# Weight chunks of a DMA-heavy encoder layer, read as two half rows of 4 KB per partition

## The chip, the cores and the metric

The kernel runs on all 8 NeuronCores of one Trainium2 chip, as one program started on every core. The metric is the time on the device of the slowest core, in microseconds. The chip has two dies of four cores; each core has its own engines (TensorE, VectorE, ScalarE, GpSimd, SyncE), its own SBUF and 16 DMA engines, which bring data from the device memory.

## The reference

One encoder layer for 256 tokens of width 2048: a combined projection, three token mixers that are gated and merged, and a feed-forward part in which every token picks its experts (8 heads, 16 of 16,384 experts each).

```python
z = x @ w_in                                   # 2048 x 17920
a_gate_in, a_x, d_q, d_k, d_v, m_q, g = split_columns(z, IN_SPLITS)
xc = centred_depthwise_conv(a_x, conv_w, conv_b)
h = rg_lru_direction(xc, ..., False) + rg_lru_direction(xc, ..., True)
br_a = gelu(a_gate_in) * h                     # branch A: recurrent unit
br_d = diff_attention(q, k, v, lam, lam_init, diff_subln)       # branch B
br_m = memory_attention(m_q, mk, mv)           # branch C, mkv = mem @ w_mem_kv
gates = sigmoid(g + b_gate)
merged = gates0 * (br_a @ w_branch_lru) + gates1 * (br_d @ w_branch_diff) + gates2 * (br_m @ w_branch_mem)
x = layer_norm(alpha * x + merged @ w_out)
y = peer_ffn(x, peer_w_q, sub_keys, peer_u, peer_v)   # top experts' rows of u and v, 128 per token
x = layer_norm(alpha * x + y)
```

## The kernel before

Each core owns 32 of the 256 tokens and computes their whole output; cores exchange nothing. So every core reads all weights, in f32, from its own copy of the inputs. All matmuls take f32.

The weights come in 248 chunks. A chunk is one transfer of SyncE's queue (`load`, L318) into one of `RAW` = 13 slots of SBUF, `raw[0]` to `raw[12]`, each 128 partitions by 2048 f32 (`UNIT`, 8 KB a partition). 216 chunks fill a slot (1 MB); the 16 of `mk` and the 16 of `mv` are 1536 wide (6 KB a partition, 768 KB). In device memory a chunk is one block, partition after partition, so a partition's row is 8 KB (or 6 KB) in one piece, and the rows of a chunk follow each other. The host lays them out so in `blocks`, `quarters` and, for `w_mk`, in the dictionary `weights`.

`chunk_order` writes the order by hand. First 64 chunks of `mq`, `a` and `g` lie between the 16 wide chunks `ax`, then `q`, `mk`, `lru` and `mv` lie between the 16 wide chunks `k`, then follow the rest of `g`, then `v`, `mem`, `diff`, `out` and `wq`. A wide chunk (`ax`, `k`) is the stationary operand of 16 matmuls over all 256 tokens (L936); the other chunks move past the 32 own tokens in four matmuls of 512 columns, or three for `mk` (L970).

SyncE issues the chunks in this order. Ahead of chunk m it waits until TensorE has finished chunk m - 13 (`pe_done`), whose slot it reuses. Between the chunks it issues `xT` (2 MB), `memr` (2 MB), `skT` (1 MB) and eight pieces of `lru_w` (512 KB each, rows of 4 KB, L329), some behind a wait of their own (L329 for the gate matmuls, L333 for the recurrent unit, L337). TensorE waits for a chunk's landing (`raw_in`) and works through the same order. Four chunks make a result group, which ScalarE copies from PSUM, TensorE folds and turns (L981), and VectorE takes.

Behind the last chunk `wq`, VectorE picks the experts, and GpSimd gathers 32 times 128 rows of `u` and of `v`, rows of 8 KB, on its own queue into the same 13 slots (L428). VectorE multiplies each `u` slot with the tokens (L911), TensorE sums the `v` slots (L1157).

Of the kernel before, what the change touches and what calls it, by code (L numbers as in the profile page):

```python
# [21 lines left out]
P = 128  # L22
CORES = 8
D = 2048
TOK = 256
OWN = TOK // CORES
KT = D // P
KQ = 4
WIDE = 512
UNIT = KQ * WIDE  # L30
MEM = 256
MEM_HEADS, MEM_DIM = 4, 384
MEM_W = MEM_HEADS * MEM_DIM
MB = MEM_W // P
MC = MEM_DIM // P
# [19 lines left out]
RAW = 13  # L55
# [112 lines left out]
def layer(nc, t_in, out):  # L168
    ctx = ExitStack()
    with ctx:  # L170
        def sb(name, shape, dt=f32, stack=ctx):
            return stack.enter_context(nc.sbuf_tensor(name, shape, dt))

        def sem(name):
            return ctx.enter_context(nc.semaphore(name))
# [10 lines left out]
        raw = [sb(f"raw{s}", [P, UNIT]) for s in range(RAW)]  # L186
# [64 lines left out]
        raw_in = [sem(f"raw_in{s}") for s in range(RAW)]  # L251
# [38 lines left out]
        def chunk_width(m):  # L290
            return MC * WIDE if ORDER[m][0] == "mk" else KQ * MEM_DIM if ORDER[m][0] == "mv" else UNIT
# [18 lines left out]
        @block.sync  # L310
        def _(sp_):
            def load(m):
                fam, g, j = ORDER[m]
                if m >= RAW:

                    sp_.wait_ge(pe_done, m - RAW + 1)
                w = chunk_width(m)
                sp_.dma_start(raw[m % RAW][:, 0:w], t_in["w_" + fam][g, j]).then_inc(raw_in[m % RAW], 16)  # L318

            sp_.dma_start(xoT[:, :, :], t_in["xoT"]).then_inc(xo_in, 16)  # L320
            for m in range(NCH):
                if m == 3:
                    sp_.dma_start(xT[:, :, :], t_in["xT"]).then_inc(xall_in, 16)
                if m in LRU_LOAD:
                    r = LRU_LOAD[m]
                    if r >= 2:

                        sp_.wait_ge(lru_mm, 2 * (r - 1))
                    sp_.dma_start(lru_w[:, r % 2, :], t_in["lru_w"][r]).then_inc(lru_in, 16)  # L329
                if m == MEM_LOAD:  # L330

                    sp_.wait_ge(summed, KT // 2)
                    sp_.dma_start(rows_[:, :, :].rearrange("p b d -> p (b d)"), t_in["memr"]).then_inc(memr_in, 16)  # L333
                if m == KEY_LOAD:

                    sp_.wait_ge(pe_done, V_END + 1)
                    sp_.dma_start(skT[:, :, :], t_in["skT"]).then_inc(sk_in, 16)  # L337
                load(m)

            sp_.wait_ge(x1_made, 2)  # L340
            sp_.dma_start(out, yn[:, :]).then_inc(out_done, 16)
            sp_.wait_ge(out_done, 16)
# [893 lines left out]
```

## Time and profile before

| | |
|---|---|
| median of 3 runs | 1011.7 us (1007.3 to 1015.93) |
| profiled execution | 1015.53 us, span of its slowest core 1013.7 us |
| spans of the 8 cores | 1005.1 to 1013.7 us |
| moved by the slowest core | 329.57 MB in 47036 packets, mean 325 GB/s |
| SyncE's queue (q1) | 37584 packets, 261.64 MB, 77.1% of 16 engines' span |
| GpSimd's queue (q0, the gathers) | 9216 packets, 67.11 MB, 19.9% |
| TensorE busy | 764.8 us, 75% |
| VectorE, ScalarE, GpSimd busy | 288.9, 167.4, 112.5 us |

The profile is of one execution, on the slowest of the cores. Its slices are 25.3 us each. A packet in it is one row that a DMA engine moves, or the 4 bytes that report the end of a transfer to a semaphore; the latter are the packets under 512 B. "DMA share" is the mean busy share of the 16 DMA engines, in which an engine that waits for memory counts as busy. TensorE waits that are shorter than its pipeline do not show.

### The profile page before, as it was taken

The numbers are of one execution on the slowest core, as the hardware profiler recorded it, in microseconds if no ns is written. First come the engines' busy times: TensorE is split into PE (matmuls) and PEld (weight loads), VectorE is DVE, ScalarE is ACT, GpSimd is POOL, SyncE is SP. The second block draws the span as 40 slices with busy tenths as digits, with TensorE's granted clock in tenths as the row PEclk, the third lists the DMA queues.
The fourth block names the chain that finished last, engine by engine and source line by source line (L and its number), as shares of the span: only waits on it lengthen the run. The fifth ranks groups of instructions, "written<-read, shape, count | busy, mean of one in ns | idle before, by whom it ended". The sixth has DMA issues, their size and how long they took to land.

```text
span 1013.7 us, 10029 instructions; the slowest of 8 cores (1005.1 to 1013.7 us)
## 1 busy us (share of the span) xinstructions
PE 764.8 (75%) x4128; PEld 426.4 (42%) x4128; DVE 288.9 (28%) x611; ACT 167.4 (17%) x319; POOL 112.5 (11%) x131
## 2 busy tenths in 40 slices
PE   2888988999999999999999777677667546333332
PEld 0555655656676666767765432122033340000000
DVE  3033333333424222120132002000021257444344
ACT  1134143414324111121002201000010010000001
POOL 1002120212012000000000000000000406232200
PEclk9999998988888899999999956555558665555555
DMA  9999999999999999999999999999999599999995
GB/s 274 337 331 335 335 326 342 335 336 333 331 337 336 335 331 342 331 337 330 337 334 334 337 335 333 330 333 340 337 327 335 189 330 333 329 329 336 327 330 198
DMA packets 47036, 329.57 MB, mean 325 GB/s; under 512 B 5232, under 2 KB 5392, under 8 KB 10768
## 3 DMA queue, kind: packets, MB, share of 16 engines
q1 hardware_dynamic: 37584, 261.64, 77.1%
q0 software_dynamic: 9216, 67.11, 19.9%
q8 instruction: 33, 0.54, 0.2%
q10 hardware_dynamic: 192, 0.19, 0.1%
q14 instruction: 11, 0.09, 0.0%
HBM read 328.66 MB, written 0.26 MB: 324 GB/s over the span
## 4 chain that ended last, share of the span: by engine, by line
DMA 53%; PE 39%; DVE 4%; another core or an unknown queue 1%; issue 1%; ACT 1%; SPq 1%; POOL 0%; ACTq 0%; DVEq 0%
PE ps L936 17%; PE ps L970 10%; DMA raw<-in_u,idx 8%; DMA raw<-in_w_out 7%; DMA raw<-in_w_ax 7%; DMA raw<-in_w_a 7%; DMA raw<-in_v,idx 6%; DMA raw<-in_w_mq 6%; PE ps L981 4%; DMA raw<-in_w_diff 4%; DMA raw<-in_w_wq 3%; DMA raw<-in_w_mem 3%; DMA raw<-in_w_v 3%; PE ps L1097 1%; PE ps L997 1%
## 5 line engine op out<-in xcount | busy, mean ns | idle before, releaser
L936 PE MATMUL ps<-xT,raw 128*128 128x256 f32 x1024 | 253.1, 410 | 15.6 <-DMA raw<-in_w_ax 15.6
L936 PEld LDWEIGHTS ps<-xT,raw 128*128 128x128 f32 x1024 | 208.7, 206 | 72.7 <-DMA raw<-in_w_ax 26.1
L1157 PE MATMUL ps<-raw,smat 128*32 128x512 f32 x256 | 61.9, 1059 | 112.4 <-DMA raw<-in_v,idx 71.8
L970 PE MATMUL ps<-raw,xoT 128*32 128x512 f32 x736 | 107.2, 656 | 18.6 <-DMA raw<-in_w_mq 15.6
L981 PEld LDWEIGHTS ps<-fold,quarters_ 128*128 128x128 f32 (+1 forms) x528 | 79.9, 230 | 61.2 <-issue 58.8
L911 DVE SCALAR_TENSOR_TENSOR raw<-raw,ps 128x2048 f32<-128x2048 f32 x32 | 73.2, 2286 | 82.0 <-DMA raw<-in_u,idx 80.7
L445 ACT ACTIVATE quarters_<-ps 128x512 f32<-128x512 f32 (+3 forms) x71 | 39.6, 564 | 332.8 <-PE ps L970 316.2
L981 PE MATMUL ps<-fold,quarters_ 128*128 128x32 f32 (+1 forms) x528 | 85.8, 312 | 2.8 <-issue 2.6
L1157 PEld LDWEIGHTS ps<-raw,smat 128*32 128x32 f32 x256 | 6.9, 140 | 166.0 <-DMA raw<-in_v,idx 144.4
L970 PE MATMUL ps<-raw,merged 128*32 128x512 f32 x256 | 51.4, 907 | 22.4 <-DMA raw<-in_w_out 14.7
L970 PE MATMUL ps<-raw,mqT 128*32 128x512 f32 x192 | 38.4, 787 | 11.6 <-DMA raw<-in_w_mem 10.8
L687 DVE COPY kT<-ps 128x256 f32<-128x256 f32 x16 | 6.8, 425 | 133.8 <-PE ps L936 133.8
L970 PE MATMUL ps<-raw,qT 128*32 128x512 f32 x128 | 30.9, 1060 | 15.2 <-DMA raw<-in_w_diff 14.8
L970 PEld LDWEIGHTS ps<-raw,xoT 128*32 128x32 f32 x736 | 17.2, 112 | 52.9 <-issue 28.2
L428 POOL DMA_INDIRECT raw<-in_u,idx x32 | 30.2, 943 | 75.2 <-PE ps L1157 39.8
L375 POOL TENSOR_TENSOR dsq<-t_r,vec 128x512 f32<-128x512 f32 x16 | 26.3, 1662 | 106.2 <-DVE t_r L662 106.2
L428 POOL DMA_INDIRECT raw<-in_v,idx x32 | 30.0, 936 | 68.6 <-DVE raw L911 64.8
L638 DVE COPY axp<-ps 128x256 f32<-128x256 f32 x16 | 6.8, 427 | 99.3 <-PE ps L936 99.3
L997 PE MATMUL ps<-xc,lru_w 128*128 128x256 f32 x128 | 34.3, 414 | 0.0
L370 POOL TENSOR_TENSOR dsq<-dec 128x1024 f32<-128x1024 f32 x8 | 15.1, 1892 | 171.4 <-ACT dec L468 171.4
L567 ACT ACTIVATE gl<-hdot 128x1 f32<-128x1 f32 x32 | 6.5, 203 | 162.5 <-DVE raw L911 160.0
L997 PEld LDWEIGHTS ps<-xc,lru_w 128*128 128x128 f32 x128 | 24.4, 201 | 17.5 <-DVE xc L644 8.4
(246 smaller groups left out, 572.7 us busy)
## 6 DMA issues: line engine op xcount, KB each, us to landing
raw<-in_w_g SPq DMA_DIRECT2D x48, 1024.0 KB, 32.0
raw<-in_w_ax SPq DMA_DIRECT2D x16, 1024.0 KB, 32.5
raw<-in_w_a SPq DMA_DIRECT2D x16, 1024.0 KB, 33.2
raw<-in_w_k SPq DMA_DIRECT2D x16, 1024.0 KB, 26.5
raw<-in_w_q SPq DMA_DIRECT2D x16, 1024.0 KB, 28.2
raw<-in_w_lru SPq DMA_DIRECT2D x16, 1024.0 KB, 28.0
raw<-in_w_v SPq DMA_DIRECT2D x16, 1024.0 KB, 29.5
raw<-in_w_diff SPq DMA_DIRECT2D x16, 1024.0 KB, 34.6
```

Source lines behind the costliest of these rows:

```text
L370: pool.tensor_tensor(dsq[:, :, :, :], dec[:, :, :, :], dec[:, :, :, :], ALU.mult).then_inc(squared, 1)
L375: last = pool.tensor_tensor(sel[:, b, :, :].rearrange("p d (t c) -> p d t c", c=CORES), hst[:, b, :, :].rearrange("p d (c t) -> p d t c", ...
L428: pool.indirect_dma_start(out=raw[m % RAW][:, :], out_offset=None, in_=t_in[table], in_offset=bass.IndirectOffsetOnAxis(ap=idx[:, n:n + 1] ...
L445: act.activation(quarters_[0:rows, n % 3, 0:cols], ps[bank][0:rows, 0:cols], ACT.Copy).then_inc(z_made, 1)
L638: dve.tensor_copy(ax_[:, 1:TOK + 1], psW[i % 2][:, 0:TOK]).then_inc(wide_read, 1)
L911: dve.scalar_tensor_tensor(u_[:, :], u_[:, :], 1.0, xrep[:, :], ALU.mult, ALU.mult, accum_out=hdot[:, n:n + 1]).then_inc(dot_made, 1)
L936: last = pe.matmul(psW[w % 2][:, 0:TOK], weights[:, k, :], xT[:, k, :], start=k == 0, stop=k == KT - 1)
L970: last = pe.matmul(ps[GROUPS[e][3]][OWN * k:OWN * (k + 1), 0:c.stop - c.start], stationary(fam, of, j, k), weights[:, k, c], start=first, ...
L981: last = pe.matmul(psT[n % 2][:, b * OWN:(b + 1) * OWN], quarters_[0:rows_of(n), n % 3, b * P:(b + 1) * P], fold[0:rows_of(n), :], start=T ...
L997: last = pe.matmul(psS[d][:, gate * TOK:(gate + 1) * TOK], lru_w[:, r % 2, ((2 * b + gate) * 2 + d) * P:((2 * b + gate) * 2 + d + 1) * P], ...
L1097: last = pe.matmul(psS[s % 2][:, k * TOK:(k + 1) * TOK], xrt[:, s % 2, b, k * P:(k + 1) * P], atT[:, b, :], start=b == 0, stop=b == 1)
L1157: last = pe.matmul(ps[BANK_N[0]][c * OWN:(c + 1) * OWN, :], smat[:, n % 2, :], raw[slot_of_v(n)][:, c * WIDE:(c + 1) * WIDE], start=n == 0 ...
```

## The change

Each chunk is stored as two halves. Half 0 holds the first half of every partition's row, half 1 the second, each 128 rows of 4 KB (3 KB for `mk` and `mv`); for a full chunk the second half lies 512 KB behind the first. The host function `halves` makes this layout. The transfer of a chunk names partition, half and column, so it reads for every partition one row of each half, and writes them beside each other into the same 8 KB of SBUF as before. Nothing else is changed: not the order, the slots, the waits, nor the loads of `xT`, `memr`, `skT` and `lru_w`, nor the gathers.

```diff
                 w = chunk_width(m)
-                sp_.dma_start(raw[m % RAW][:, 0:w], t_in["w_" + fam][g, j]).then_inc(raw_in[m % RAW], 16)
+                sp_.dma_start(raw[m % RAW][:, 0:w].rearrange("p (s c) -> p s c", s=2), t_in["w_" + fam][g, j].rearrange("s p c -> p s c")
+                              ).then_inc(raw_in[m % RAW], 16)
...
+    def halves(a):
+
+        return np.ascontiguousarray(a.reshape(a.shape[:-1] + (2, a.shape[-1] // 2)).swapaxes(-3, -2))
+
     def blocks(w):
 
-        return np.ascontiguousarray(w.reshape(KT, P, -1, P).transpose(2, 1, 0, 3)).reshape(-1, 1, P, UNIT)
+        return halves(w.reshape(KT, P, -1, P).transpose(2, 1, 0, 3).reshape(-1, 1, P, UNIT))
 
     def quarters(w, cols=WIDE, blocks_=KQ):
 
         rows = w.shape[0] // P // blocks_
         v = w.reshape(rows, blocks_, P, w.shape[1] // cols, cols).transpose(3, 0, 2, 1, 4)
-        return np.ascontiguousarray(v).reshape(-1, rows, P, blocks_ * cols)
+        return halves(np.ascontiguousarray(v).reshape(-1, rows, P, blocks_ * cols))
...
-        "w_mk": np.ascontiguousarray(w_kv[:, :MEM_W].T.reshape(MEM_HEADS, MC, P, D // WIDE, WIDE).transpose(0, 3, 2, 1, 4)
-                                     ).reshape(MEM_HEADS, D // WIDE, P, MC * WIDE),
+        "w_mk": halves(np.ascontiguousarray(w_kv[:, :MEM_W].T.reshape(MEM_HEADS, MC, P, D // WIDE, WIDE).transpose(0, 3, 2, 1, 4)
+                                     ).reshape(MEM_HEADS, D // WIDE, P, MC * WIDE)),
```

On SyncE's queue, at the start of the program, this stands before the change (`xoT` and `xT` are the tokens, `lru_w` the gate weights, the others weight chunks):

```order
L320 DMA xoT<-in_xoT 128x512
L329 DMA lru_w<-in_lru_w 128x1024
L318 DMA raw<-in_w_mq 128x2048 x3
L323 DMA xT<-in_xT 128x4096
L318 DMA raw<-in_w_mq 128x2048
L318 DMA raw<-in_w_ax 128x2048
L318 DMA raw<-in_w_mq 128x2048 x4
```

And this with it, at the same place:

```order
L321 DMA xoT<-in_xoT 128x512
L330 DMA lru_w<-in_lru_w 128x1024
L318 DMA raw<-in_w_mq 128x2x1024 x3
L324 DMA xT<-in_xT 128x4096
L318 DMA raw<-in_w_mq 128x2x1024
L318 DMA raw<-in_w_ax 128x2x1024
L318 DMA raw<-in_w_mq 128x2x1024 x4
```

No transfer moved; each weight transfer has two rows per partition in place of one, and lines behind L318 count one more.

## Rows read from the trace of the kernel before

**Rows 1.** The page's head and 40 slices: DMA engines' busy tenths, GB/s.
```profile
span 1013.7 us, 10029 instructions; the slowest of 8 cores (1005.1 to 1013.7 us)
...
DMA  9999999999999999999999999999999599999995
GB/s 274 337 331 335 335 326 342 335 336 333 331 337 336 335 331 342 331 337 330 337 334 334 337 335 333 330 333 340 337 327 335 189 330 333 329 329 336 327 330 198
```

**Rows 2.** The page's DMA totals and SyncE's queue: packets, MB, share of engines.
```profile
DMA packets 47036, 329.57 MB, mean 325 GB/s; under 512 B 5232, under 2 KB 5392, under 8 KB 10768
...
q1 hardware_dynamic: 37584, 261.64, 77.1%
```

**Rows 3.** Busy time by stage, core 7; the first row names the columns.
```profile
core 7: us, PE busy (x) PEld busy (x) DVE busy (x) ACT busy (x) POOL busy (x), PEclk, DMA share, GB/s
30.00:165.00 135.00, 118.88 (x641) 77.45 (x642) 42.23 (x79) 45.46 (x83) 17.39 (x10) 0.97 1.00 333
...
195.00:565.00 370.00, 362.69 (x2026) 246.31 (x2030) 100.72 (x236) 79.34 (x141) 25.27 (x22) 0.92 1.00 334
565.00:795.00 230.00, 159.97 (x902) 56.77 (x894) 29.32 (x90) 17.91 (x33) 3.69 (x2) 0.59 0.97 325
...
830.00:1000.00 170.00, 61.44 (x262) 8.84 (x260) 79.71 (x93) 9.14 (x35) 47.73 (x51) 0.51 0.99 330
```

**Rows 4.** Windows of 4 us on core 4, columns as in rows 3.
```profile
796.00:800.00 4.00, 4.00 (x19) 2.27 (x18) 0.83 (x4) 0.00 (x0) 1.85 (x2) 0.50 0.00 0
800.00:804.00 4.00, 4.00 (x19) 2.11 (x18) 0.36 (x2) 0.00 (x0) 3.05 (x4) 0.50 0.77 246
...
820.00:824.00 4.00, 0.00 (x0) 0.00 (x0) 3.73 (x17) 0.00 (x0) 0.00 (x0) 0.70 1.02 346
```

**Rows 5.** The same windows on core 5.
```profile
796.00:800.00 4.00, 4.00 (x21) 2.11 (x21) 0.00 (x0) 0.00 (x0) 3.19 (x4) 0.56 0.98 401
800.00:804.00 4.00, 2.23 (x20) 0.60 (x18) 0.00 (x0) 0.00 (x0) 2.92 (x5) 1.00 1.01 426
...
820.00:824.00 4.00, 0.00 (x0) 0.00 (x0) 3.72 (x18) 0.40 (x2) 0.00 (x0) 0.50 1.03 340
```

**Rows 6.** SyncE's timeline at the start: start us, us in the instructions, transfers.
```profile
1.72 1.55 SPq L318 DMA_DIRECT2D raw<-in_w_mq  x3
...
8.58 3.22 SPq L318 DMA_DIRECT2D raw<-in_w_ax  x1
```

**Rows 7.** The page's DMA issues: count, KB each, median us to landing.
```profile
raw<-in_w_g SPq DMA_DIRECT2D x48, 1024.0 KB, 32.0
```

**Rows 8.** SyncE's waits, 0 to 800 us: us in total, times, longest us.
```profile
SPq L318 <- PE ps L970: 311.3, 161, 11.4
...
SPq L329 <- PE ps L997: 29.2, 6, 9.9
```

**Rows 9.** DMA totals from 475 to 525 us.
```profile
DMA packets 2711, 16.75 MB, mean 335 GB/s; under 512 B 302, under 2 KB 302, under 8 KB 1773
```

**Rows 10.** DMA totals from 550 to 600 us.
```profile
DMA packets 2298, 16.75 MB, mean 335 GB/s; under 512 B 256, under 2 KB 256, under 8 KB 256
```

**Rows 11.** Windows of 4 us on core 7 around seven loads of lru_w.
```profile
50.00:54.00 4.00, 4.00 (x21) 3.51 (x20) 0.00 (x0) 0.00 (x0) 0.00 (x0) 1.00 1.01 324
84.00:88.00 4.00, 4.00 (x24) 2.71 (x22) 0.64 (x2) 2.03 (x5) 0.00 (x0) 1.00 0.95 312
116.00:120.00 4.00, 4.00 (x20) 3.54 (x19) 1.28 (x2) 3.34 (x6) 0.00 (x0) 1.00 0.97 334
150.00:154.00 4.00, 4.00 (x22) 3.14 (x24) 0.19 (x1) 1.09 (x3) 0.00 (x0) 1.00 1.01 336
182.00:186.00 4.00, 4.00 (x21) 3.51 (x20) 1.28 (x2) 2.05 (x4) 1.86 (x2) 1.00 0.98 317
215.00:219.00 4.00, 4.00 (x16) 3.37 (x16) 0.30 (x1) 2.40 (x6) 0.00 (x0) 0.81 1.01 326
248.00:252.00 4.00, 4.00 (x17) 3.40 (x16) 1.28 (x2) 3.34 (x6) 0.37 (x1) 0.81 0.90 308
```

## The prediction

> **What bounds the kernel now.** I read the page's 40 slices first, then the queues, then busy time by stage, then who waits, and last the places where one core streams without its neighbour. In the slices the reader is to see that the DMA row stands at 9 almost throughout and that GB/s stays between 326 and 342 in every slice but the first, the 32nd and the last [rows 1]. The queue view says where the bytes go: 261.64 MB of 329.57 MB run on q1, SyncE's queue [rows 2]. Of these 248 are weight chunks: 216 of 1,048,576 B and 32 of 786,432 B, 251.7 MB. At 335 GB/s they take 251.7 / 0.335 = 751 us of the 1013.7 us span, and one large chunk takes 3.13 us. Every 1% on that rate is worth 7.5 us.
>
> The stages [rows 3] show the same rate under very different work on TensorE: 333 GB/s from 30 to 165 us, 334 from 195 to 565, 325 from 565 to 795 (the last microseconds of it hold the end of the weights), 330 in the gathers behind them. From 195 to 565 us TensorE is busy 362.69 of 370 us, so that stage is held by TensorE and by DMA at once. From 565 to 795 it is busy 159.97 of 230 us and follows the DMA.
>
> What holds the rate is seen where a neighbour pauses. From 796 to 800 us core 4 moved nothing while core 5 moved 401 GB/s, on rows of the same 8 KB; in the next 4 us, when core 4 began again (246), core 5 reached 426. (Each core's times count from its own start.) When both stream, from 820 to 824 us, they have 346 and 340 [rows 4, 5]. So a core's 16 DMA engines can pull 426 GB/s, and two cores together are held near 670. One 8 KB row takes 16 x 8192 / 426 = 308 ns of an engine at the rate alone and 16 x 8192 / 335 = 391 ns at the usual one: 83 ns, 21%, is waiting for something that the neighbour shares. That is read from rate and neighbour; no row names the memory itself.
>
> **The change part by part.** *Instructions.* No engine gains, loses or moves one. The SP queue holds the same DMAs in the same order, each weight transfer now 128x2x1024 in place of 128x2048. Bytes, slots, waits and the layout in SBUF stay, so matmuls, evictions and everything behind them cost what they did.
>
> *Issue on SP.* A transfer is issued in 1.55 / 3 = 0.52 us while the queue has room; once it is full the same instruction takes 3.22 us, a chunk's own time [rows 6]. Twice the rows may cost between 0.52 and 1.04 us. Both are hidden by the 3.13 us that a chunk takes to move, so the term is 0. Without that cover it would be 248 x 0.52 = 129 us.
>
> *Depth of the queue.* A chunk lands a median 32.0 us after its issue [rows 7], which is 32.0 / 3.13 = 10.2 chunks in flight of 13 slots. If what fills up is a count of rows, then with two rows for one only half as many chunks fit, 5.1, about 16 us of work. What SP does between issues must then be shorter than 16 us for the DMA engines not to run dry. Its longest wait for a free slot is 11.4 us and its longest for the gate matmuls (L997) is 9.9 us [rows 8]. Both are under 16, so the term is 0; behind a waiting SP only later loads stand. Price if the cover is gone: a rival, below.
>
> *Twice the rows.* 31,744 rows of 8 or 6 KB become 63,488 of 4 or 3 KB. No stage of the kernel before runs on 4 KB rows, so I bound the cost by the two nearest rows. The one end: from 475 to 525 us most rows are those of w_mv, 6 KB. That stretch holds 2711 - 302 = 2409 data packets, and 16.75 MB; from 550 to 600 us, on 8 KB rows alone, it is 2298 - 256 = 2042, and 16.75 MB as well [rows 9, 10]. 18% more packets, the same bytes in the same 50 us: the packets' own cost went into the 83 ns of waiting. By this the term is 0. The other end: lru_w is loaded in rows of 4 KB, 512 KB at a time, and the 4 us around each of seven such loads show 324, 312, 334, 336, 317, 326 and 308 GB/s [rows 11], a mean of 322.4. At that rate the weights would take 251.7 / 0.3224 = 781 us, 30 us more. These loads are small and mixed with 8 KB rows, the neighbour needn't be at its own at that time, and single 4 us windows scatter by tens of GB/s. The other comparison runs over 50 us, 12 times as long as one of these. I take its value, 0, and keep the 30 us for the range.
>
> *A gain* isn't excluded: finer pieces of two cores' streams could interleave better. The nearest row for its size is the pair at 346 and 340 GB/s [rows 4, 5], mean 343: 251.7 / 0.343 = 734, 17 us less; 346 on both would give 727, 24 us less. TensorE doesn't cut this off. In its own stage, 370 us long, DMA would get 2.3% or 8.5 us ahead, under 3 chunks for the 13 slots; the lead is used up after 565, where TensorE has 70 us to spare [rows 3].
>
> The sum: 0 + 0 + 0. The profiled execution took 1015.5 us (span 1013.7 and 1.8 around it), 0.4% over the median of the runs shown, 1011.7. I forecast the median, 1012.
>
> **Where the Trainium skill speaks.** On the shared bound, the row is core 5 at 426 GB/s with core 4 idle and 346 and 340 together [rows 4, 5]. The Trainium skill's page "HBM Reference", section "Specifications (TRN2)", says that two cores share a stack, that one alone reaches about 425 GB/s and that each gets about 358 when both stream. The trace agrees with the first; the second lies above what it shows.
>
> Two of its rules pull apart on this change. "DMA: Bandwidth & Descriptors", section "iDMA fabric", has a load stream of 1 MiB per DMA in 4 KiB rows at about 702 GB/s for two cores, thus 351 each; by that figure the weights would take an estimated 717 us, and the kernel 978. The same page, section "Latency and other measured facts", gives 207 GB/s in place of a full 214 for rows spaced 512 KiB apart, which is the distance between the two halves here; by that ratio the weights would take an estimated 26 us more. No run here shows either yet.
>
> **The rivals.**
> *A: faster, the shared memory gives more with 4 KB pieces.* For it: 21% of a row's time is waiting, so there is something to gain, and pairs have touched 343. Against it: 6 KB rows brought nothing in 50 us. Price 17 us at 343, 24 at 346: 988 to 995. It decides when the rate passes 335 x 1.0135 = 339.5 GB/s, which is 10 us. The page's 351 is the strong form of this.
> *B: slower, 4 KB rows cost the memory or the engines more.* For it: the mean 322.4 beside lru_w; each row also has a fixed part, and two rows half a MB apart alternate on one engine. Against it: the same 6 KB stretch. Price at most 30 us, 1042; half of that, 1027, where part of it is hidden. It decides below 330.5 GB/s.
> *C: slower, the queue runs dry.* Place: SP's six waits for the gate matmuls before 300 us, if the shorter queue held only 8 us of work in place of 16. Price: up to 6 x (9.9 - 8) = 11 us, 1023. Against it: 16 us is my estimate from 32.0, and the waits' mean is 29.2 / 6 = 4.9 us.
> *D: no change because the rows are put together again.* The destination is still 8 KB in one piece, the source isn't. Time 1012. The packet count would stay at 37,584 on q1.
>
> **How the numbers follow.** No change, the forecast and D together: 0.40, with its own range 1004 to 1020, about the spread of the runs shown. A: 0.32. B: 0.24, C: 0.04. Faster or slower means by over 1%, about what a measurement of this kernel can tell from no change. So faster 0.32, same 0.40, slower 0.28. The lower end is A at 346 on both cores, 988, less the 4 us by which the lowest run shown lies under the median: 984. Stronger forms of A are left out, about 0.1. The upper end stands 24 us above the forecast, between B's half and its full price: 1036; about 0.08 lies beyond.
>
> **What would show it.** The q1 packets: about 37,584 + 31,744 = 69,300; if not, D. GB/s in the slices 3 to 30: 333 to 337 says the forecast, 340 and more A, 330 and less B. The gathers at 330 must stay as they were in every case, since they aren't touched. Time to landing of a chunk: about 16 us says that the queue counts rows; SP's issue time then stays near 3 us while it is full. DMA shares below 9 before 300 us, where they are now 9, say C. TensorE's waits for weight chunks behind 565 us grow under B and shrink under A. The forecast falls if the rate on 4 KB rows differs from that on 6 and 8 KB rows by over 1.35%, for which the 6 KB stretch is the only long witness.

## The result, and the profile after

The changed kernel is slower: 1026.2 us median against 1010.4, a ratio of 1.0142 with a 95% interval of 1.0085 to 1.0199. In one of its four runs, of 1040.7 us, the cores of one die ran at a lower clock; the ratio leaves that run out, and the median of the other three is 1023.5 us. The profiled execution took 1023.5 us, its slowest core 1021.7 us. That is core 1; before it was core 7. The page of core 1, head, clock, DMA and queue, beside [rows 1, 2]:

```profile
span 1021.7 us, 10029 instructions; the slowest of 8 cores (1009.8 to 1021.7 us)
...
PEclk9999998899999979888887897555557755555555
DMA  9999999999999999999899999999999798999995
GB/s 280 340 332 334 332 334 330 334 335 331 338 330 326 337 325 337 333 330 302 245 320 340 327 332 330 342 328 336 335 334 332 244 334 274 340 343 345 329 345 212
DMA packets 78780, 329.57 MB, mean 323 GB/s; under 512 B 5232, under 2 KB 5392, under 8 KB 70160
...
q1 hardware_dynamic: 69328, 261.64, 77.0%
```

Two things are to be seen. The packets on SyncE's queue went from 37,584 to 69,328, so every weight row was split. And in slices 19 and 20 (460 to 511 us) the rate is 302 and 245 GB/s, where before it was 330 and 337; TensorE's clock there is at 8 tenths. Windows of 10 us in that stretch, first core 1, then core 7 (columns as in [rows 3]):

```profile
480.00:490.00 10.00, 10.00 (x70) 7.23 (x72) 2.37 (x7) 1.19 (x2) 0.00 (x0) 0.81 0.60 207
490.00:500.00 10.00, 10.00 (x44) 7.16 (x36) 0.00 (x0) 0.60 (x1) 0.00 (x0) 0.81 0.87 258
500.00:510.00 10.00, 10.00 (x61) 6.61 (x61) 2.38 (x7) 0.49 (x1) 0.00 (x0) 0.81 0.87 259
```

```profile
480.00:490.00 10.00, 10.00 (x69) 6.96 (x68) 2.37 (x7) 0.49 (x1) 0.00 (x0) 1.00 0.99 334
490.00:500.00 10.00, 10.00 (x69) 6.91 (x68) 2.34 (x7) 0.02 (x1) 0.00 (x0) 1.00 0.99 317
500.00:510.00 10.00, 10.00 (x66) 7.42 (x70) 2.34 (x7) 0.47 (x1) 0.00 (x0) 1.00 1.00 331
```

On core 1 TensorE is busy all the time at a granted clock of 0.81, and the DMA engines stand idle for 40% of the first window; that TensorE frees their slots too late is the likely reason. Such a stretch is called a hole below. On core 7, at full clock, there is none. So two explanations were open: the rate of the transfers (R), and where the clock falls (K). A third (Q) was the shorter queue. The landing times and SyncE's timeline, beside [rows 6, 7]:

```profile
raw<-in_w_g SPq DMA_DIRECT2D x48, 1024.0 KB, 22.6
```

```profile
4.62 0.93 SPq L318 DMA_DIRECT2D raw<-in_w_ax  x1
5.58 17.33 SPq L318 DMA_DIRECT2D raw<-in_w_mq  x4
```

SyncE issues a transfer of 256 rows in 0.93 us at most and is then held by a full queue. A chunk lands a median 22.6 us after its issue, not 32.0. The gathers, whose rows of 8 KB were not touched, ran at 329 to 341 GB/s on the eight cores from 830 to 980 us, beside 323 to 338 before: they did not get slower.

### The profile page after: what moved, and what is told of

It reads as the page before. It is cut to its first block, busy times and chain, and to the rows that moved or that the text cites. A ratio compares the mean times of both kernels' runs of the same rounds, so it can differ in the third digit from the quotient of the medians.

```text
span 1021.7 us, 10029 instructions; the slowest of 8 cores (1009.8 to 1021.7 us)
## 1 busy us (share of the span) xinstructions
PE 762.5 (75%) x4128; PEld 429.1 (42%) x4128; DVE 288.6 (28%) x611; ACT 167.5 (16%) x319; POOL 112.5 (11%) x131
## 3 DMA queue, kind: packets, MB, share of 16 engines
q1 hardware_dynamic: 69328, 261.64, 77.0%
## 4 chain that ended last, share of the span: by engine, by line
DMA 53%; PE 38%; DVE 4%; another core or an unknown queue 2%; issue 1%; ACT 1%; SPq 1%; POOL 0%; ACTq 0%; DVEq 0%
DMA raw<-in_w_ax 19%; PE ps L937 18%; PE ps L971 9%; DMA raw<-in_u,idx 7%; DMA raw<-in_w_diff 7%; DMA raw<-in_v,idx 6%; DMA raw<-in_w_k 5%; DMA raw<-in_w_out 4%; PE ps L982 3%; DMA raw<-in_w_mem 2%; DMA raw<-in_w_wq 2%; PE ps L1098 2%; PE ps L1044 1%; DVE raw L912 1%
## 5 line engine op out<-in xcount | busy, mean ns | idle before, releaser
L971 PE MATMUL ps<-raw,xoT 128*32 128x512 f32 x736 | 104.0, 639 | 22.3 <-DMA raw<-in_w_mq 15.1
L998 PE MATMUL ps<-xc,lru_w 128*128 128x256 f32 x128 | 31.9, 392 | 0.0
L971 PEld LDWEIGHTS ps<-raw,merged 128*32 128x32 f32 x256 | 6.7, 130 | 55.6 <-DMA raw<-in_w_out 27.6
## 6 DMA issues: line engine op xcount, KB each, us to landing
raw<-in_w_g SPq DMA_DIRECT2D x48, 1024.0 KB, 22.6
```

What stands on the lines that cost most here:

```text
L971: last = pe.matmul(ps[GROUPS[e][3]][OWN * k:OWN * (k + 1), 0:c.stop - c.start], stationary(fam, of, j, k), weights[:, k, c], start=first, ...
L998: last = pe.matmul(psS[d][:, gate * TOK:(gate + 1) * TOK], lru_w[:, r % 2, ((2 * b + gate) * 2 + d) * P:((2 * b + gate) * 2 + d + 1) * P], ...
```

## The experiments

**Before and after once more.** Both unchanged.

> The kernel before once more, unchanged. It shows how far the place of the clock's fall moves by itself. Theory R (the 4 KB rows cost the two cores of a pair some of their rate; in the stretches without a hole the two traces differ by 0.5 to 0.8%): 1.000 of before, DMA share 0.99 or more from 30 to 780 us on every core, as in the first profile. Theory K (the loss is a hole in the transfers between 470 and 520 us, on the cores whose TensorE clock stands at 0.81 there, and which stretch gets the low clock is chance): also 1.000 in time, but some core of this profile may show the clock at 0.81 between 400 and 520 us, and then a DMA share under 0.9 there, with 8 KB rows too. Theory Q (the queue holds fewer chunks in flight, 22.6 us in place of 32.0, and so runs dry): no hole in any core, whatever the clock.

> The changed kernel once more. R: 1.005 to 1.008 of before if only the rate is at work, GB/s 332 to 333 in the stretches where the DMA share is 0.99. K: 1.00 to 1.02, as the clock falls; cores with the clock at 1.00 between 400 and 520 us have no hole and end within 5 us of before, cores at 0.81 there end 8 to 12 us later. Q: 1.014 again, and holes on cores with the full clock as well.

The kernel before took 1006.5 to 1019.6 us in five runs, beside 1010.2 to 1029.8 in seven of its reference, so the copies can't be told apart. The changed kernel took 1.0138 of it (1.0088 to 1.0188). In both profiles cores 0 to 3 have a hole and cores 4 to 7 have none. Core 7 of the kernel before:

```profile
100.00:450.00 350.00, 327.02 (x1834) 219.52 (x1832) 109.58 (x232) 95.20 (x165) 36.14 (x21) 0.96 1.00 340
465.00:520.00 55.00, 53.42 (x348) 37.25 (x347) 13.59 (x39) 4.18 (x10) 0.00 (x0) 1.00 1.00 336
```

Core 7 of the changed kernel, at nearly the same clock, has a lower rate than any hole-free core with 8 KB rows:

```profile
100.00:450.00 350.00, 322.92 (x1775) 216.97 (x1774) 106.74 (x223) 95.46 (x164) 36.18 (x21) 0.95 1.00 331
465.00:520.00 55.00, 55.00 (x355) 39.90 (x353) 10.13 (x31) 3.77 (x8) 0.00 (x0) 1.00 1.00 326
```

Cores 4 to 7 ended at 993.6 to 995.8 us with rows of 8 KB and at 1011.8 to 1018.0 us with rows of 4 KB, on average 21 us apart without any hole. K had given such cores 5 us at most, R 1.005 to 1.008: both fell short. The first pair of profiles showed less: 334 to 336 GB/s before and 331 to 333 after, from 100 to 450 us on the eight cores, because the kernel before ran slower there than in any later profile with 8 KB rows (338 to 340 on cores without a hole). Why it did is not known.

**Smaller rows.** Four quarters with rows of 2 KB.

```diff
-... .rearrange("p (s c) -> p s c", s=2)
+... .rearrange("p (s c) -> p s c", s=4)
-a.reshape(a.shape[:-1] + (2, a.shape[-1] // 2))
+a.reshape(a.shape[:-1] + (4, a.shape[-1] // 4))
```

> The chunks in four quarters with rows of 2 KB, four rows per partition; all else as in the changed kernel. About 132,800 packets on SyncE's queue. R: the loss grows with the packets, three times as many added as by the change, so 1.5 to 2.5% of the weights' rate and 1.015 to 1.025 of before by rate alone. K: no more than the change itself, 1.00 to 1.02. Q: the queue holds half as many chunks again, about 12 us, and since SyncE's longest wait for a slot is 10 to 11 us it is dry now and then: holes in many places, 1.03 or more.

It took 1.0396 (1.0339 to 1.0453), beyond what R had written for rate alone and far beyond K. Core 6 of it:

```profile
100.00:450.00 350.00, 317.19 (x1705) 213.14 (x1706) 106.89 (x220) 94.72 (x163) 36.26 (x21) 0.93 1.00 318
465.00:520.00 55.00, 51.98 (x347) 37.20 (x346) 9.90 (x30) 4.84 (x9) 0.00 (x0) 1.00 0.99 311
```

The DMA share is 1.00 and 0.99 although a chunk now lands a median 17.2 us after its issue (`w_g`). On all eight cores the share from 100 to 450 us is 0.99 or 1.00. So Q falls: the engines don't run dry, they move less while busy.

**The distance of the halves.** Rows of 4 KB, but both rows of a partition beside each other; and as its control rows of 8 KB with the same padding behind each.

```diff
-t_in["w_" + fam][g, j].rearrange("s p c -> p s c")
+t_in["w_" + fam][g, j][:, :, 0:w // 2]      # [p, s, c + 64], from the changed kernel
...
-t_in["w_" + fam][g, j]
+t_in["w_" + fam][g, j][:, 0:w]              # [p, c + 64], from the kernel before
```

> Rows of 4 KB as in the change, but the two rows of a partition lie beside each other in device memory with 256 B of padding behind each, in place of 512 KB apart. Same packets as the changed kernel. R, if the size of the packets is what costs: same as the changed kernel, 1.005 to 1.015. If the distance of 512 KB is what costs: 1.000. K: 1.00 to 1.02, by the clock between 400 and 520 us. Q: same as the changed kernel, since the queue holds as many rows.

> The kernel before with 256 B of padding behind every partition's row in device memory: rows of 8 KB (6 KB for mk and mv), no longer one contiguous block. The control to the padded rows of 4 KB. R with the row's size as cause: 1.000 of before within 0.5%, 334 to 340 GB/s. If the loss of the padded 4 KB rows came from the lost contiguity: 1.01 and 331 to 332 GB/s, as those.

The padded 4 KB rows took 1.0160 (1.0100 to 1.0221), the padded 8 KB rows 1.0001 (0.9946 to 1.0056), each against the kernel before on its own chip. What costs is the size of the row, not the 512 KB between the halves nor a block that is no longer contiguous.

**Where the clock falls.** A third profile of the kernel before.

> The kernel before a third time, for a profile: which cores have TensorE's clock at 0.81 between 400 and 520 us. K: a core at 0.81 there has a DMA share under 0.9 in that stretch, a core at 1.00 hasn't, with rows of 8 KB too. R: 334 to 340 GB/s from 100 to 450 us.

Cores 2 and 7 of it, 480 to 500 us, both with rows of 8 KB:

```profile
480.00:500.00 20.00, 20.00 (x99) 14.78 (x100) 2.38 (x7) 1.04 (x2) 0.00 (x0) 0.81 0.81 292
```

```profile
480.00:500.00 20.00, 20.00 (x128) 14.76 (x128) 4.22 (x13) 0.98 (x2) 0.00 (x0) 1.00 1.00 332
```

The hole is there on core 2, at a clock of 0.81, without any change to the rows. So K is right that a hole comes with a low clock, and wrong as the cause of the loss: both kernels have it on some cores in some executions, and cores without it lose as well. In the padded 8 KB kernel cores 2 and 3 had a hole (on core 2 a DMA share of 0.73 from 465 to 520 us) and ended at 1011.5 and 1010.1 us, the other six at 992.4 to 1000.5: about 12 us. In the third profile cores 2 and 3 ended at 997.4 and 1002.2, the others at 996.4 to 999.7: hardly anything. K also expected no hole at a clock of 1.00, and missed. On cores 0 and 1 of the repeated changed kernel and of the padded 4 KB kernel the share was 0.84 to 0.90 at a clock of 1.00 in the same stretch, on cores 2 and 3 of the padded 8 KB kernel 0.73 and 0.79 at 0.99. On all six the clock was 0.81 to 0.84 on average from 100 to 450 us, so TensorE was probably late from there. Holes stood on 14 of 24 cores in three profiles with rows of 4 KB and on 8 of 32 in four with rows of 8 KB. Whether rows of 4 KB make them more frequent is not settled by so few.

**The rate by itself.** The two kernels without the stage that TensorE holds: the wide chunks are multiplied by 4 of their 16 blocks.

```diff
-                for k in range(KT):
+                for k in range(4):
```

> The kernel before, but each wide chunk (ax, k) is multiplied by 4 of its 16 blocks only; the other 12 of the 16 matmuls are left out, so the output isn't the layer's. All transfers stay. TensorE then waits for the DMA engines everywhere, and no hole can come from a low clock. All theories: DMA share 0.99 to 1.00 from 30 to 780 us on every core, 0.985 to 1.000 of the kernel before. GB/s as in the kernel before on this chip, 334 to 340.

> The changed kernel with the same 4 of 16 blocks in the wide chunks (output not the layer's). Against the thin kernel with 8 KB rows, only the rows differ and no hole hides or adds to it. R: GB/s from 100 to 450 us at 331 to 332 beside 335 to 340, so 1.0 to 2.4% off the weights' 750 us: 8 to 18 us slower than the thin kernel with 8 KB rows. K alone: the same time as that one within 3 us.

These two, the thin kernels, took 0.9957 (0.9920 to 0.9995) and 1.0154 (1.0054 to 1.0254): 1002.6 and 1021.7 us, 19.1 us apart. Core 7 of the two, 8 KB rows first:

```profile
100.00:450.00 350.00, 262.91 (x1330) 136.29 (x1323) 110.18 (x235) 96.80 (x167) 36.15 (x21) 0.80 1.00 339
465.00:520.00 55.00, 37.18 (x212) 19.33 (x212) 13.58 (x39) 2.78 (x7) 0.00 (x0) 0.78 1.00 340
```

```profile
100.00:450.00 350.00, 256.38 (x1281) 133.44 (x1281) 110.12 (x232) 95.42 (x164) 36.15 (x21) 0.79 1.00 331
465.00:520.00 55.00, 33.88 (x186) 15.85 (x186) 12.61 (x37) 2.07 (x4) 0.00 (x0) 0.75 1.00 327
```

No holes, the share 1.00 in both, and 339 against 331 GB/s: 251.7 / 0.331 - 251.7 / 0.339 = 18 us, nearly all of the 19.1. This is the loss of rate that R names, by itself.

**The law of it, and the other direction.** Thin kernels again on one chip, with rows of 2 KB, of 8 KB, and with 92 pairs of chunks in rows of 16 KB; and the pairs in the whole kernel.

```diff
-sp_.dma_start(raw[m % RAW][:, 0:w], t_in["w_" + fam][g, j]).then_inc(raw_in[m % RAW], 16)
+if two:   # m and m + 1 full, slots beside each other, waits for pe_done of both slots
+    sp_.dma_start(raw_all[:, s * UNIT:(s + 2) * UNIT], t_in["w_pairs"][PAIRS.index(m)]).then_inc(raw_in[s], 16)
```

> The thin kernel with 8 KB rows once more, as the reference on this chip: 0.996 of before, 338 to 340 GB/s, or 334 to 336 if this chip runs like the one of the first profile.

> Rows of 2 KB, thin as the others (output not the layer's). Cost per row, 5,952 more per engine at 9.3 ns: 55 us over the thin kernel with 8 KB rows, about 1,057 us, 317 to 318 GB/s. If the first doubling is partly hidden and later ones not, more than three times the 19 us of the thin 4 KB rows: over 57 us. If the queue ran dry: DMA share under 0.98 from 100 to 450 us.

> The pairs with 4 of the 16 matmuls of each wide chunk, as in the other thin kernels (output not the layer's). Only rows differ from the thin kernel with 8 KB. Cost per row: 5 to 7 us faster than it, GB/s 341 to 342 where most rows are 16 KB. Shared limit at 8 KB: the same time and 339 GB/s.

> The other direction: 92 pairs of neighbouring full chunks lie together in device memory and come in one transfer of 2 MB with rows of 16 KB, into two slots beside each other; the other 64 chunks come as before. 92 x 128 = 11,776 packets fewer on SyncE's queue, 736 per DMA engine. If each row costs an engine about 9.3 ns that nothing absorbs (the 4 KB rows: 18 us for 1,984 more rows per engine), 736 fewer give 7 us back: 0.993 of before. Against that a pair waits for both of its slots and lands as a whole, which may take some back: 0.990 to 1.005. If rows of 8 KB are already limited by the shared memory alone: 1.000 or above.

| thin kernel | rows added per engine | time of before | us |
|---|---|---|---|
| 16 KB pairs | -736 | 0.9957 (0.9928 to 0.9986) | 1001.2 |
| 8 KB | 0 | 0.9964 (0.9934 to 0.9993) | 1001.9 |
| 4 KB (the other chip) | 1984 | 1.0154 (1.0054 to 1.0254) | 1021.7 |
| 2 KB | 5952 | 1.0434 (1.0377 to 1.0490) | 1050.7 |

Per added row that is 19.1 us / 1984 = 9.6 ns for 4 KB and (1050.7 - 1001.9) / 5952 = 8.2 ns for 2 KB: about the same on average. The second doubling alone, (1050.7 - 1021.7) / 3968 across two chips, is 7.3 ns. Core 7 with 2 KB, then with pairs:

```profile
100.00:450.00 350.00, 250.59 (x1240) 128.69 (x1242) 108.93 (x224) 96.26 (x165) 35.36 (x21) 0.79 1.00 319
```

```profile
100.00:450.00 350.00, 253.10 (x1307) 132.55 (x1307) 112.02 (x235) 97.81 (x167) 36.11 (x21) 0.82 1.00 341
```

The pairs gained 2 GB/s there, and from 580 to 740 us they ran at 341 to 343 GB/s on the eight cores beside 337 to 340, but they gained no time that can be told from none. The 7 us weren't found, and where the gain in rate went isn't shown. In the whole kernel the pairs were slower, 1.0108 (1.0058 to 1.0158). On cores 2 and 3, at a clock of 1.00 from 465 to 520 us, there was no hole, and they ended at 996.1 and 996.2 us. The other six had one, at 0.81, and ended at 1007.5 to 1017.6. That so many have one would fit that a pair needs both of its slots free (not tried by itself). Core 0 of the pairs:

```profile
460.00:480.00 20.00, 19.46 (x107) 13.53 (x107) 2.81 (x9) 2.07 (x4) 0.00 (x0) 0.81 0.77 239
480.00:500.00 20.00, 20.00 (x111) 14.63 (x110) 2.37 (x7) 1.79 (x3) 0.00 (x0) 0.81 0.61 169
```

No kernel that does the whole work beat the one before.

## Why the prediction was half right

The time, 1026.2 us, lies in the range, but not where the forecast put it: it is near rival B at half its price (1027 had been written), with 0.24 against 0.40 for no change. The sum, 0 + 0 + 0, was wrong in its last term. That the range holds the result is owed to the 30 us of the seven windows kept for it, and that half of them fits so well is luck: the half had no working behind it.

- *The bound* was read rightly: every 1% of the transfers' rate is 7.5 us, and 2.4% less rate (339 to 331) gave 19 us in the thin pair. Cores without a hole in the whole kernels lay 21 us apart. The times of the whole kernels, that of the slowest core, differ by 14 to 16 us; holes on either side may hide the rest, which is not shown. The 335 GB/s of the sum was the rate of that one profile.
- *Instructions and issue* were right: order and counts are the same, 0.93 us of issue hide behind a chunk's 3.1 us.
- *Depth of the queue*: that it gets shorter was right, its size wasn't: 22.6 us, not 16. Nor is a fixed count of rows what fills it: chunks in flight times rows per chunk is about 1,300 with rows of 8 KB, 1,800 with 4 KB and 2,700 with 2 KB. The conclusion, nothing lost by it, held down to 17.2 us with rows of 2 KB.
- *Twice the rows* is the step that failed. "[T]he packets' own cost went into the 83 ns of waiting. By this the term is 0." The runs show 8 to 10 ns for each added row that the waiting did not hide: the 1,984 more rows per engine cost 19 us in the thin pair, 9.6 ns each, not 0. The witness was too weak for the claim. In its 50 us [rows 9, 10] there were 2409 - 2042 = 367 more packets, 23 per engine; at 9.6 ns that is 0.2 us, 0.4% or 1.5 GB/s, less than windows on 8 KB rows alone differ by: 335 in rows 10, 334 from 600 to 650 us, 332 from 700 to 750 us (below). It couldn't tell 0 from 19 us, and I set it above the seven windows [rows 11] because it was long, without working out what it would have shown under the other answer. Those windows pointed the right way and too far: 322 where whole stretches of 4 KB rows run at 331. In two of them the DMA share is 0.95 and 0.90, so a part of their loss is idle engines and not the row.

```profile
DMA packets 2293, 16.70 MB, mean 334 GB/s; under 512 B 255, under 2 KB 255, under 8 KB 255
DMA packets 2281, 16.60 MB, mean 332 GB/s; under 512 B 256, under 2 KB 256, under 8 KB 256
```

- *Rival A*, and with it the figure of the Trainium skill ("DMA: Bandwidth & Descriptors", section "iDMA fabric": 702 GB/s for two cores in rows of 4 KiB, thus an estimated 351 per core), fell: in the four profiles of three kernels with 4 KB rows the eight cores ran at 330 to 333 from 100 to 450 us. The Trainium skill's row pitch of 512 KiB (same page, section "Latency and other measured facts") is one from partition to partition; here only the two halves lie so far apart. It has no part in the loss: near and far rows cost the same, 1.0160 and 1.0138. The estimate of 26 us from it (25 by its ratio) came near the measured loss by accident.
- *Rival C* fell: in the profile of the changed kernel the DMA row of core 1 stands at 9 before 300 us, and the share from 30 to 165 us is 1.00 on all eight cores. *D* fell with 69,328 packets.
- The hole in the TensorE stage, from hardly anything to about 12 us on a core, was in no part of the prediction. It belongs to both kernels, but since the time is that of the slowest of eight cores, it can move a single execution by nearly as much as the change does.

## What to carry to other kernels

When every engine is full and the rate is shared, the time that a transfer waits is not free room by itself: here each added row cost 8 to 10 ns on average, from 8 KB down to 2 KB, so rows should not be cut without a reason. Before a stretch of the trace is taken as proof that a cost is hidden, work out what the stretch would show if it were not; if the difference is below its scatter, it proves nothing. Longer rows bought with coarser transfers were no gain: in pairs of slots the kernel was slower by 1.1%.

## What was not expected of the hardware

A pair of cores held near 340 GB/s each, while one alone reached 426 in the gathers [rows 5], looked like a hard shared limit. If it were one, rows of 4 KB would have run into it at the same rate. They ran at 331 and rows of 2 KB at 319, with DMA shares of 1.00: per 8 KB an engine took 16 x 8192 / 339 = 387 ns, 2 x 16 x 4096 / 331 = 396 ns and 4 x 16 x 2048 / 319 = 411 ns. So more rows cost time although the engines waited for a part of it. Two readings fit: a row costs its engine a fixed time that the waiting does not take up, or what the two cores share gives less on shorter rows. No run has a core stream 4 KB rows beside an idle neighbour for more than a few microseconds, which would tell them apart. Why rows of 16 KB gave no measurable time back by the same sum stays open.
